# Splitting the exact top-256 selection of an encoder layer between VectorE and GpSimd

## The chip, the core and the metric

One core of a Trainium2 chip runs the whole layer as one program. TensorE (PE) does the matrix products, VectorE (DVE) and ScalarE (ACT) the work on their results, GpSimd (POOL) work on SBUF alone, and SyncE (SP) starts transfers. Each engine takes its own instructions in order; semaphores are all that ties one engine to another. The metric is the device time of one execution in microseconds (us), the median of several.

## The reference, cut to what matters

The layer has a band attention (group A), a sparse attention (group B) and a feed-forward part. Group B scores every key for every query and lets each query attend to its 256 best keys; among equal scores the key of the lower index wins, as `top_k` has it.

```
score = einsum('bth,bths->bts', wi, relu(einsum('bthd,bsd->bths', qi, ki)))
score = where(admissible, score, NEG)
_, sel = top_k(score, 256)           # per query
# attention of group B over keys sel, with a relative bias
```

## The kernel before

The 1024 prompt tokens are eight tiles of 128 queries (t = 0 to 7); the 32 new tokens are tile 8, the sample. Tiles 0 and 1 have no more than 256 keys, so a selection is needed for t = 2 to 8, over `width_b(t)` = 128(t+1) keys (384 to 1024), and 1056 for the sample.

**Finding the limits.** In the projections and the band attention, 24 bisections narrow a lower and an upper limit per query (`R_LO`, `R_HI`) around the 256th best score. VectorE counts for tiles 2 to 5 (line 679), ScalarE for 6 to 8 (line 721).

**Selecting.** `select` then turns a tile's scores into a mask that is 0 at the chosen keys and 1e30 elsewhere, in six parts on VectorE: keys above the upper limit and their number (689); how many are still needed (691) and the candidates between the limits (693); a running sum over the candidates (695, a scan); candidates whose running number is within the need (697); both kinds together (699); 0 or 1e30 (701).

**Where these parts stand.** Both attentions run over 36 pairs of heads (tile t, pair c), step s = 4t + c, with eight more steps in which the pipeline drains. In a step PE forms the scores of pair s (line 1120, "the QK product" below), transposes the weights of pair s-2 (1135) and multiplies older ones with the values (1106). VectorE adds the mask or bias to the two heads and takes a row minimum (1239, "the masks"); in the sparse attention an addition to PSUM precedes it (1233, "the bias addition"). ACT takes the exponential (1211), and ACT and VectorE copy transposes out of PSUM (1181). The QK product of step s waits for both masks of step s-1; the masks wait for it.

At the end of each VectorE step comes one *background step*, number x = x0 + s (`background_step`): bisections up to x = 72, then six parts for each tile. The band starts at x0 = 51. So tile 2 is selected in band steps 22 to 27, tile 8 in sparse steps 14 to 19; the band's eight drain steps carry background steps too.

**GpSimd.** Six steps after a tile's first pair a reciprocal of its row sums (1194) goes to DRAM and comes back spread over partitions; GpSimd multiplies the tile's output with it in place (1085, "the normalisation"). The band and the sparse attention are two blocks: no engine starts the second before all have ended the first.

Of the kernel before, what the change touches and what calls it, by code (L numbers as in the profile page):

```python
# [27 lines left out]
ALU = mybir.AluOpType  # L28
# [7 lines left out]
NT = SEQ // P + 1  # L36
# [4 lines left out]
TOPK = 256  # L41
# [6 lines left out]
BIG = 1e30  # L48
# [3 lines left out]
BISECTIONS = 24  # L52
# [14 lines left out]
R_LO, R_HI, R_MID, R_CNT, R_P, R_NP = 376, 384, 392, 400, 408, 416  # L67
# [25 lines left out]
def rows_of(t):  # L93
    return DEC if t == SAMPLE else P
# [11 lines left out]
def width_b(t):  # L106
    return PAST + DEC if t == SAMPLE else P * (t + 1)


def score_at(t):  # L110

    return SC + sum(width_b(s) for s in range(2, t))
# [525 lines left out]

def background_step(x):

    return ("bisect", x // 3, x % 3) if x <= 3 * BISECTIONS else ("select", 2 + (x - 3 * BISECTIONS - 1) // 6, (x - 3 * BISECTIONS - 1) % 6)


def searcher(nc, dve, T, ctx):

    bis, mid_ready, counted, links = ctx.bis, ctx.mid_ready, ctx.counted, ctx.links

    def link(ins_):

        links[0] += 1  # L650
        ins_.then_inc(bis, 1)
        dve.wait_ge(bis, links[0])

    def bisect(i, part):

        lo, hi, mid, cnt, p, np_ = (T(a, 7) for a in (R_LO, R_HI, R_MID, R_CNT, R_P, R_NP))
        if part == 0 and i > 0:
            dve.wait_ge(counted, len(ACT_COUNTS) * i)  # L660
            n_act = len(ACT_COUNTS)
            wide = T(R_CNT + 7 - n_act, n_act)
            link(nc.vector.scalar_tensor_tensor(wide, wide, -0.5, T(R_MIDCOUNT, n_act), ALU.mult, ALU.add))
            nc.vector.tensor_scalar(p, cnt, float(TOPK), None, ALU.is_ge).then_inc(bis, 1)
            links[0] += 1
            link(nc.vector.tensor_scalar(np_, cnt, float(TOPK), None, ALU.is_lt))
            nc.vector.copy_predicated(lo, p.bitcast(I32), mid).then_inc(bis, 1)
# [13 lines left out]

    def select(t, part):


        r, w = rows_of(t), width_b(t)
        x, sure, cand = T(score_at(t), w, r), T(SCR[0], w, r), T(SCR[1], w, r)
        need = T(R_NEED, 1, r)
        if part == 0:
            link(nc.vector.tensor_scalar(sure, x, T(R_HI + t - 2, 1, r), 0.0, ALU.is_gt, ALU.add, accum_out=T(R_NSURE, 1, r)))
        elif part == 1:  # L690
            nc.vector.tensor_scalar(need, T(R_NSURE, 1, r), -1.0, float(TOPK), ALU.mult, ALU.add).then_inc(bis, 1)
            links[0] += 1
            link(nc.vector.scalar_tensor_tensor(cand, x, T(R_LO + t - 2, 1, r), sure, ALU.is_ge, ALU.subtract))
        elif part == 2:
            link(nc.vector.tensor_tensor_scan(x, cand, cand, 0.0, ALU.add, ALU.max))
        elif part == 3:
            link(nc.vector.scalar_tensor_tensor(cand, x, need, cand, ALU.is_le, ALU.mult))
        elif part == 4:
            link(nc.vector.tensor_tensor(sure, sure, cand, ALU.add))
        elif part == 5:  # L700
            link(nc.vector.tensor_scalar(x, sure, -BIG, BIG, ALU.mult, ALU.add))

    def step(x):
        kind, i, part = background_step(x)
        if kind == "bisect":
            bisect(i, part)
        else:
            select(i, part)

    return step  # L710
# [14 lines left out]
def project(ctx, nc, ins, outs, sem, T, T3, B, view, ident, h_cut, w_cut, **_):  # L725
# [3 lines left out]
    ki_in, aux_turned, aux_read = sem("ki_in"), sem("aux_turned"), sem("aux_read")  # L729
    idx_mm, relu_done, acc_done, limits = sem("idx_mm"), sem("relu_done"), sem("acc_done"), sem("limits")  # L730
    ctx.bis, ctx.mid_ready, ctx.counted = sem("bis"), sem("mid_ready"), sem("counted")
    ctx.links = [0]
    w_in = ins["w_in"][0].rearrange("(t p) n -> p t n", p=P)
    ki_raw = score_at(SAMPLE)
# [192 lines left out]
PAIRS = [(t, c) for t in range(NT) for c in range(HEADS // 2)]  # L927
RT = 864
AUX_AT = 8
KB_RAW = BIAS_A + 2 * NTOK  # L930


# [22 lines left out]
def attention(band, ctx, nc, ins, outs, sem, T, T3, B, view, ident, d_rinv, d_strip_a, d_strip_b, **_):  # L955
# [17 lines left out]
    NBUF = len(pbuf)  # L973
    q_at = QA if band else QB
    x0 = ctx.searched
    LAST_X = 3 * BISECTIONS + 6 * (NT - 2)
    d_r = d_rinv[0 if band else 1]


# [48 lines left out]
    with nc.Block() as block:  # L1028
# [39 lines left out]
        @block.gpsimd  # L1068
        def _(pool):
            if band:  # L1070
                nc.gpsimd.memset(T(R_M01, 256), 0.0).then_inc(edge_done, 1)
                pool.wait_ge(edge_done, 1)
                nc.gpsimd.memset(T(R_M01 + 192, 64, 64), BIG).then_inc(edge_done, 1)
                for i, lo, hi in ((0, 0, 2), (1, 2, HEADS)):
                    pool.wait_ge(bias_in[i], 16)
                    pool.wait_ge(edge_done, 2 + 2 * i)
                    nc.gpsimd.memset(T3(BIAS_A, HEADS, 640)[0:64, lo:hi, 576:640], BIG).then_inc(edge_done, 1)
                    pool.wait_ge(edge_done, 3 + 2 * i)
                    nc.gpsimd.memset(T3(BIAS_A, HEADS, 640)[64:128, lo:hi, 0:64], BIG).then_inc(edge_done, 1)
            for t in range(NT):  # L1080
                r = rows_of(t)
                pool.wait_ge(rinv_in, 32 * t + 32)
                pool.wait_ge(o_read, t + 1)
                o = view(T(q_at + P * t, 1), [[NTOK, 4], [1, r]])
                nc.gpsimd.tensor_tensor(o, o, view(T(BC, 1), [[P, 4], [1, r]]), ALU.mult).then_inc(normed, 1)
# [110 lines left out]
        @block.scalar  # L1196
        def _(act):
            def leave(t):

                r = rows_of(t)  # L1200
                act.wait_ge(pv_mm, tile_group[t] + 1)
                nc.scalar.copy(view(T(q_at + P * t, 1), [[NTOK, 4], [1, r]]), view(B(7, 1), [[P, 4], [1, r]])).then_inc(o_read, 1)

            for s in range(steps):
                for u in ((2 * s - 2, 2 * s - 1) if 0 <= s - 1 < NP else ()):
                    t, c = PAIRS[u // 2]
                    r, w = rows_of(t), width(t)
                    act.wait_ge(masked, u + 1)
                    if u % 8 == 0 and t >= 2:
                        act.wait_ge(ring_mm, item_of[("R", t - 2, 0, 0)] + 1)  # L1210
                    nc.scalar.activation(T(pbuf[u % NBUF], w, r), T(pbuf[u % NBUF], w, r), ACT.Exp, bias=T(R_NM + u % 16, 1, r),
                                         scale=-1.0, accum_out=T(R_SUM + 8 * (t % 2) + u % 8, 1, r)).then_inc(exp_done, 1)
                for j in range(len(plan[s])):
                    if reader[first[s] + j] == "a":
                        kind, u = plan[s][j][:2]
                        for t in range(NT):
                            if kind == "T" and u % 2 == 0 and tile_group[t] + PV_LAG + 1 == t_seq[first[s] + j] // 2:
                                leave(t)
                        read_item(act, "a", first[s] + j)
                if s == NP + LAG:  # L1220
                    leave(SAMPLE)
                if x0 + s <= LAST_X:
                    act_count(nc, act, T, ctx, x0 + s)

        @block.vector
        def _(dve):
# [15 lines left out]
            for s in range(steps):  # L1242
                if s < NP:
# [8 lines left out]
                    for u in (2 * s, 2 * s + 1):  # L1252
# [3 lines left out]
                        if band:  # L1256
                            if s < 2:
                                dve.wait_ge(edge_done, 4 + 2 * s)
                            other = T(BIAS_A + 640 * h + (0 if t == SAMPLE else first_key(t) - (P * t - WIN)), w, r)
                        else:  # L1260
                            dve.wait_ge(part, ready)
                            other = T(R_M01 + P * (1 - t), w) if t < 2 else T(score_at(t), main, r)
                        nm = T(R_NM + u % 16, 1, r)
                        if main == w:
# [12 lines left out]
                for j in range(len(plan[s])):  # L1277
                    if reader[first[s] + j] == "v" and plan[s][j][0] != "X":
                        read_item(dve, "v", first[s] + j)
                if x0 + s <= LAST_X:  # L1280
                    step(x0 + s)
    ctx.searched = x0 + steps

# [614 lines left out]
```

## Time and profile before

| | us |
|---|---|
| median of 3 runs (1729.9 to 1732.46) | 1732.3 |
| the profiled execution, its own time | 1729.48 |
| span of its trace, first to last instruction | 1727.7 |
| PE busy in the span | 1540.9 (89%) |
| DVE busy | 763.1 (44%) |
| ACT busy | 635.7 (37%) |
| POOL busy | 167.4 (10%) |

The busy shares are means over stages that have different limits. The band attention lies at about 446 to 614 us of the span, the sparse attention from 614.9 us on. Times of rows are us from the span's start; PE runs at 2.4 GHz where its granted clock reads 1.00 and at 1.2 GHz where it reads 0.50.

### The profile page before, as it was taken

Reading aid. Unit: us, or ns where it says so; the run is one execution under the profiler, and the core shown is the slowest. Engines: PE = TensorE matmul, PEld = TensorE weight load, DVE = VectorE, ACT = ScalarE, POOL = GpSimd, SP = SyncE. Lnnn points to the kernel's source line nnn. Section 1 sums busy time; section 2 is a strip of 40 time slices with the busy share of each in tenths; the row PEclk is TensorE's granted clock in tenths of the full one; section 3 lists DMA queues with packets and bytes.
Section 4 is the critical chain, followed back from the end, with each engine's and each line's share of the span. In section 5 each row is a group of like instructions: output and inputs, shape, how many; then the busy total and the mean of one; then the engine's idle time right before and its main releaser. Section 6 shows DMA issues by size and latency. Waiting matters only on the chain. (4 is left out here: it accounts for less than half of the span.)

```text
span 1727.7 us, 24006 instructions
## 1 busy us (share of the span) xinstructions
PE 1540.9 (89%) x9370; PEld 1287.8 (75%) x9370; DVE 763.1 (44%) x1501; ACT 635.7 (37%) x1254; POOL 167.4 (10%) x156
## 2 busy tenths in 40 slices
PE   2699799998688868986997999999999999999997
PEld 0476685688455535654785999999999998887876
DVE  2411238888677788643563111111111113455454
ACT  3210235576676546753443111111111112443432
POOL 2131110112000000001121000000000001011020
PEclk9899899999789969986998999999999999999999
DMA  9377310011301020004322111111111113644442
GB/s 310 142 268 238 87 32 24 19 44 31 139 14 40 20 45 20 14 7 143 112 85 68 49 43 42 49 49 37 48 49 49 40 45 121 226 135 133 149 143 90
DMA packets 116325, 146.80 MB, mean 85 GB/s; under 512 B 15616, under 2 KB 91728, under 8 KB 114160
## 3 DMA queue, kind: packets, MB, share of 16 engines
q1 hardware_dynamic: 114384, 140.70, 25.2%
q0 software_dynamic: 1856, 4.98, 0.9%
q8 instruction: 52, 0.85, 0.2%
q14 instruction: 33, 0.27, 0.1%
HBM read 128.61 MB, written 19.02 MB: 85 GB/s over the span
## 5 line engine op out<-in xcount | busy, mean ns | idle before, releaser
L1602 PE MATMUL ps<-h_hi,w_hi 128*128 128x352 f32 x1056 | 340.8, 323 | 4.7 <-DVE w_lo L1642 4.7
L1602 PE MATMUL ps<-h_lo,w_hi 128*128 128x352 f32 x1056 | 341.9, 324 | 0.0
L1602 PE MATMUL ps<-h_hi,w_lo 128*128 128x352 f32 x1056 | 341.6, 323 | 0.0
L1602 PEld LDWEIGHTS ps<-h_hi,w_hi 128*128 128x128 f32 x1056 | 199.2, 189 | 4.8 <-DVE w_lo L1642 4.8
L1602 PEld LDWEIGHTS ps<-h_hi,w_lo 128*128 128x128 f32 x1056 | 199.2, 189 | 0.0
L1602 PEld LDWEIGHTS ps<-h_lo,w_hi 128*128 128x128 f32 x1056 | 199.1, 189 | 0.0
L1642 DVE TENSOR_TENSOR w_lo<-raw_weights,w_hi 128x1024 fp32r<-128x1024 f32 x44 | 53.7, 1222 | 235.9 <-ACT w_hi L1616 235.9
L909 PE MATMUL ps<-h_hi,wb_hi 128*128 128x352 f32 x384 | 128.1, 334 | 20.2 <-ACT queries L798 9.6
L1740 PE MATMUL ps<-w_hi,a_hi 128*128 128x512 f32 x352 | 137.7, 391 | 3.9 <-DVE a_lo L1552 3.7
L1740 PE MATMUL ps<-w_hi,a_lo 128*128 128x512 f32 x352 | 137.0, 389 | 0.0
L1740 PE MATMUL ps<-w_lo,a_hi 128*128 128x512 f32 x352 | 137.0, 389 | 0.0
L909 PE MATMUL ps<-h_lo,wb_hi 128*128 128x352 f32 x384 | 124.4, 324 | 0.0
L909 PE MATMUL ps<-h_hi,wb_lo 128*128 128x352 f32 x384 | 124.4, 324 | 0.0
L1616 ACT CAST w_hi<-raw_weights 128x1024 fp32r<-128x1024 f32 x44 | 46.3, 1054 | 199.8 <-PE ps L1602 199.0
L1648 DVE TENSOR_TENSOR hidden<-silu_gate,ps 128x352 f32 (+1 forms) x66 | 30.5, 517 | 183.4 <-PE ps L1602 183.4
L1623 ACT ACTIVATE silu_gate<-ps 128x352 f32<-128x352 f32 x66 | 25.9, 465 | 232.3 <-PE ps L1602 232.3
L909 PEld LDWEIGHTS ps<-h_hi,wb_hi 128*128 128x128 f32 x384 | 72.6, 189 | 36.6 <-issue 24.4
L721 ACT ACTIVATE scores<-scores,small 128x896 f32<-128x896 f32 (+2 forms) x72 | 80.8, 1122 | 36.9 <-DVE small L674 34.0
L1740 PEld LDWEIGHTS ps<-w_hi,a_hi 128*128 128x128 f32 x352 | 66.0, 188 | 20.0 <-DVE a_lo L1552 6.4
L679 DVE TENSOR_SCALAR_CACHE_REDUCE scores<-scores,small 128x384 f32<-128x384 f32 (+1 forms) x96 | 77.6, 808 | 2.6
L1740 PEld LDWEIGHTS ps<-w_hi,a_lo 128*128 128x128 f32 x352 | 66.1, 188 | 13.8
L1740 PEld LDWEIGHTS ps<-w_lo,a_hi 128*128 128x128 f32 x352 | 66.1, 188 | 13.6
(221 smaller groups left out, 2688.8 us busy)
## 6 DMA issues: line engine op xcount, KB each, us to landing
front_work<-in_w_ada SPq DMA_DIRECT2D x24, 1024.0 KB, 7.0
raw_more<-in_w_down SPq DMA_DIRECT2D x34, 512.0 KB, 3.4
raw_weights<-in_w_down SPq DMA_DIRECT2D x32, 512.0 KB, 3.2
raw_weights<-in_w_gate SPq DMA_DIRECT2D x22, 512.0 KB, 3.7
raw_weights<-in_w_up SPq DMA_DIRECT2D x22, 512.0 KB, 3.8
w_raw<-in_w_in SPq DMA_DIRECT2D x32, 256.0 KB, 2.9
values_keys<-in_x_prompt SPq DMA_DIRECT2D x4, 1024.0 KB, 17.0
attention_work<-scratch_rinv SPq DMA_DIRECT2D x32, 128.0 KB, 3.1
```

The costliest lines, as they stand in the source:

```text
L679: link(nc.vector.tensor_scalar(T(SCR[t % 2], w, r), T(score_at(t), w, r), T(R_MID + t - 2, 1, r), 0.0, ALU.is_ge, ALU.add, accum_out=T(R_C ...
L721: nc.scalar.activation(T(COUNT_JUNK, w, r), T(score_at(t), w, r), ACT.Sign, bias=T(R_MID + t - 2, 1, r), scale=-1.0, accum_out=T(R_CNT + t ...
L909: mm = nc.tensor.matmul(B(c, CH), w_cut[n % 2][a][:, P * k:P * k + P], h_cut[b][:, at:at + CH], start=(half == 0 and k == 0 and i == 0), s ...
L1602: mm = nc.tensor.matmul(B(3 * i + c, CH), cut[i][a][:, P * k:P * k + P], h[:, NTOK * k + CH * c:NTOK * k + CH * (c + 1)], start=(k == 0 an ...
L1616: nc.scalar.copy(cut[i][0][:, :], raw_of(i)).then_inc(cut_hi[i], 1)
L1623: a = nc.scalar.activation(sg[:, CH * c:CH * (c + 1)], B(c, CH), ACT.Silu)
L1642: nc.vector.tensor_tensor(cut[i][1][:, :], raw_of(i), cut[i][0][:, :].bitcast(F32), ALU.subtract).then_inc(cut_lo[i], 1)
L1648: a = nc.vector.tensor_tensor(hidden[:, bass.ds(f * NTOK + CH * c, CH)], sg[:, CH * c:CH * (c + 1)], B(3 + c, CH), ALU.mult)
L1740: mm = nc.tensor.matmul(out, a_cut[a][:, at:at + P], w_cut[b][w][:, 512 * half:512 * half + 512], start=(f == 0 and c == 0), stop=(f == FT ...
```

## The change

VectorE keeps three operations a tile besides a one-column one: the *complement* of the sure keys with its count, the candidates, and the scan. GpSimd does four: the comparison with the need, its product with the candidates, the difference from the complement, and the scaling with 1e30. The two work arrays of a tile rotate through three buffers; `scanned` tells GpSimd that a tile's scan is done, and `selected` counts GpSimd's operations back to VectorE. VectorE waits on it before the first part (tile t-2 finished) and before the second part of tile t (tile t-1 finished), and before a sparse mask (its own tile finished). Three background steps a tile instead of six; the band carries 37 of them (s = 0 to 36), so that tiles 2 to 6 are scanned in the band and 7 and 8 in sparse steps 0 to 5. `SELECT_AFTER` lists the tiles that GpSimd finishes ahead of each normalisation.

```diff
-    return ("bisect", ...) if x <= 3 * BISECTIONS else ("select", 2 + (x - 3 * BISECTIONS - 1) // 6, (x - 3 * BISECTIONS - 1) % 6)
+    return ("bisect", ...) if x <= 3 * BISECTIONS else ("select", 2 + (x - 3 * BISECTIONS - 1) // 3, (x - 3 * BISECTIONS - 1) % 3)
+def select_buffers(t):
+    return [SCR[0], SCR[1], COUNT_JUNK][2 * t % 3], [SCR[0], SCR[1], COUNT_JUNK][(2 * t + 1) % 3]
...
+            if t >= 4:
+                dve.wait_ge(ctx.selected, 4 * (t - 3))
+            link(nc.vector.tensor_scalar(not_sure, x, T(R_HI + t - 2, 1, r), 0.0, ALU.is_le, ALU.add, accum_out=T(R_NSURE, 1, r)))
+            link(nc.vector.tensor_scalar(need, T(R_NSURE, 1, r), 1.0, float(TOPK - w), ALU.mult, ALU.add))
         elif part == 1:
+            if t >= 3:
+                dve.wait_ge(ctx.selected, 4 * (t - 2))
+            link(nc.vector.scalar_tensor_tensor(cand, x, T(R_LO + t - 2, 1, r), not_sure, ALU.is_ge, ALU.mult))
         elif part == 2:
+            nc.vector.tensor_tensor_scan(x, cand, cand, 0.0, ALU.add, ALU.max).then_inc(ctx.scanned, 1)
...
+SELECT_AFTER = (((), (), (), (), (), (2, 3), (4,), (5,), (6,)), ((7,), (8,), (), (), (), (), (), (), ()))
...
+    BACKGROUND = len(PAIRS) + 1 if band else steps
+    LAST_X = 3 * BISECTIONS + 3 * (NT - 2)
...
+            def finish_selection(t):
+                pool.wait_ge(ctx.scanned, t - 1)
+                nc.gpsimd.tensor_scalar(x, x, T(R_NEED + t, 1, r), None, ALU.is_le).then_inc(ctx.selected, 1)
+                pool.wait_ge(ctx.selected, 4 * t - 7)
+                nc.gpsimd.tensor_tensor(cand, x, cand, ALU.mult).then_inc(ctx.selected, 1)
+                pool.wait_ge(ctx.selected, 4 * t - 6)
+                nc.gpsimd.tensor_tensor(x, not_sure, cand, ALU.subtract).then_inc(ctx.selected, 1)
+                pool.wait_ge(ctx.selected, 4 * t - 5)
+                nc.gpsimd.tensor_scalar(x, x, BIG, None, ALU.mult).then_inc(ctx.selected, 1)
             for t in range(NT):
+                for t2 in SELECT_AFTER[0 if band else 1][t]:
+                    finish_selection(t2)
...
+                            if t >= 2:
+                                dve.wait_ge(ctx.selected, 4 * (t - 1))
...
-                if x0 + s <= LAST_X:
+                if s < BACKGROUND and x0 + s <= LAST_X:
                     step(x0 + s)
-    ctx.searched = x0 + steps
+    ctx.searched = x0 + BACKGROUND
```

GpSimd's queue at the end of the band and the start of the sparse attention was this (a branch ends and opens a block; `queries` is the normalisation):

```order
L1085 TENSOR_TENSOR queries<-queries,attention_work 128x4x128 [waits o_read_a,rinv_in_a] x8
L1085 TENSOR_TENSOR queries<-queries,attention_work 128x4x32 [waits o_read_a,rinv_in_a]
L1028 UNCONDITIONAL_BRANCH
L1068 UNCONDITIONAL_BRANCH [waits barrier_Pool_Activation_PE_DVE_SP_gather]
L1085 TENSOR_TENSOR queries<-queries,attention_work 128x4x128 [waits o_read_b,rinv_in_b] x8
```

and is now this, from the normalisation of tile 7 on (line numbers of the changed kernel):

```order
L1108 TENSOR_TENSOR queries<-queries,attention_work 128x4x128 [waits o_read_a,rinv_in_a]
L1093 TENSOR_SCALAR scores<-scores,small 128x896 [waits scanned]
L1095 TENSOR_TENSOR scores<-scores 128x896 [waits selected]
L1097 TENSOR_TENSOR scores<-scores 128x896 [waits selected]
L1099 TENSOR_SCALAR scores<-scores 128x896 [waits selected]
L1108 TENSOR_TENSOR queries<-queries,attention_work 128x4x32 [waits o_read_a,rinv_in_a]
L1034 UNCONDITIONAL_BRANCH
L1074 UNCONDITIONAL_BRANCH [waits barrier_Pool_Activation_PE_DVE_SP_gather]
L1093 TENSOR_SCALAR scores<-scores,small 128x1024 [waits scanned]
L1095 TENSOR_TENSOR scores<-scores 128x1024 [waits selected]
L1097 TENSOR_TENSOR scores<-scores 128x1024 [waits selected]
L1099 TENSOR_SCALAR scores<-scores 128x1024 [waits selected]
```

The four operations of tile 6 now stand before the last normalisation of the band, and those of tile 7 before the first of the sparse attention.

VectorE's queue in the band's drain steps was this, after the last reciprocal:

```order
L1194 RECIPROCAL small<-ps 8x32
L699 TENSOR_TENSOR scores<-scores 128x640
L701 TENSOR_SCALAR scores<-scores 128x640
L689 TENSOR_SCALAR scores,small<-scores,small 128x768
L691 TENSOR_SCALAR small<-small 128x1
L693 SCALAR_TENSOR_TENSOR scores<-scores,small 128x768
L695 SCALAR_TENSOR_TENSOR scores<-scores 128x768
L697 SCALAR_TENSOR_TENSOR scores<-scores,small 128x768
L1028 UNCONDITIONAL_BRANCH
```

and is now this, from the second part of tile 6 on (704 is the scan):

```order
L702 SCALAR_TENSOR_TENSOR scores<-scores,small 128x896
L1204 COPY values_keys<-ps 128x4x32
L1208 COPY attention_work<-ps 32x32
L704 SCALAR_TENSOR_TENSOR scores<-scores 128x896
L1204 COPY values_keys<-ps 128x4x32
L1208 COPY values_keys<-ps 32x32
L1217 RECIPROCAL small<-ps 8x32
L1034 UNCONDITIONAL_BRANCH
```

Nothing of the selection is left behind the last reciprocal; tile 6, the wider one, has taken the place of tile 4 ahead of it.

## Rows read from the trace of the kernel before

**Rows 1.** Waits of PE, 615 to 640 us: who for whom, total us, times, longest.
```profile
PE ps L1120 <- DVE small L1239: 7.3, 8, 1.3
```
**Rows 2.** The same, 640 to 686 us.
```profile
PE ps L1120 <- DVE small L1239: 8.3, 10, 2.1
```
**Rows 3.** Timeline of PE in the band: start, us, operation, [idle before <- releaser].
```profile
557.47 1.35 PE L1120 MATMUL ps<-scores,queries 64*128 64x512 f32 x8 [0.45 <-DVE small L1239]
```
**Rows 4.** Timeline of DVE in the band, the same step.
```profile
558.14 0.61 DVE L697 SCALAR_TENSOR_TENSOR scores<-scores,small 128x384 f32<-128x384 f32 x1
...
561.17 0.82 DVE L1239 CUSTOM_DVE_ANT_0 attention_work<-ps,attention_work 128x640 f32<-128x640 f32 x1 [1.37 <-PE ps L1135]
```
**Rows 5.** Timeline of DVE at the end of the band.
```profile
599.24 0.95 DVE L1194 RECIPROCAL small<-ps 8x128 f32<-8x128 f32 x1 [0.27 <-PE ps L1162]
...
607.80 0.34 DVE L1194 RECIPROCAL small<-ps 8x32 f32<-8x32 f32 x1
...
613.35 1.03 DVE L697 SCALAR_TENSOR_TENSOR scores<-scores,small 128x768 f32<-128x768 f32 x1
```
**Rows 6.** Timeline of POOL at the end of the band.
```profile
605.35 1.36 POOL L1085 TENSOR_TENSOR queries<-queries,attention_work 128x512 f32<-128x512 f32 x1 [16.17 <-DMA attention_work<-scratch_rinv]
612.56 1.00 POOL L1085 TENSOR_TENSOR queries<-queries,attention_work 128x128 f32<-128x128 f32 x1 [5.85 <-DMA attention_work<-scratch_rinv]
```
**Rows 7.** PE in the sparse attention: QK of steps 0, 1, 7, 11, 19.
```profile
614.91 0.80 PE L1120 MATMUL ps<-values_keys,queries 64*128 64x128 f32 x4 [6.52 <-PEq L1028]
616.84 0.80 PE L1120 MATMUL ps<-values_keys,queries 64*128 64x128 f32 x4 [1.14 <-DVE small L1239]
...
632.99 1.23 PE L1120 MATMUL ps<-values_keys,queries 64*128 64x256 f32 x4
...
646.24 0.92 PE L1120 MATMUL ps<-values_keys,queries 64*128 64x384 f32 x4 [0.29 <-DVE small L1239]
...
680.46 1.35 PE L1120 MATMUL ps<-values_keys,queries 64*128 64x512 f32 x8
```
**Rows 8.** DVE: bias additions of steps 1, 7, 11, 19, and tile 7.
```profile
617.76 0.50 DVE L1233 TENSOR_TENSOR ps<-ps,attention_work 128x128 f32<-128x128 f32 x2
...
635.02 0.76 DVE L1233 TENSOR_TENSOR ps<-ps,attention_work 128x256 f32<-128x256 f32 x2
...
639.67 1.28 DVE L689 TENSOR_SCALAR_CACHE_REDUCE scores<-scores,small 128x1024 f32<-128x1024 f32 x1
...
642.92 1.28 DVE L693 SCALAR_TENSOR_TENSOR scores<-scores,small 128x1024 f32<-128x1024 f32 x1
...
646.97 2.21 DVE L695 TENSOR_TENSOR_SCAN scores<-scores 128x1024 f32<-128x1024 f32 x1
...
649.22 0.76 DVE L1233 TENSOR_TENSOR ps<-ps,attention_work 128x256 f32<-128x256 f32 x2
...
682.66 0.76 DVE L1233 TENSOR_TENSOR ps<-ps,attention_work 128x256 f32<-128x256 f32 x2
```
**Rows 9.** Groups of POOL instructions, whole span: busy us, mean ns, idle before.
```profile
L1861 POOL TENSOR_TENSOR result_work<-result_work 128x1024 f32<-128x1024 f32 x5 | 15.6, 3129 | 10.3 <-DVE result_work L1817 10.3
...
L1495 POOL TENSOR_TENSOR out_work<-out_work 128x1024 f32<-128x1024 f32 x1 | 2.4, 2380 | 9.0 <-DMA out_work<-in_g_mix_post 9.0
...
L1071 POOL MEMSET small<- 128x256 f32 x1 | 0.3, 312 | 11.0 <-POOLq L763 11.0
L365 POOL TENSOR_SCALAR_AFFINE_SELECT small<-small 128x128 f32<-128x128 f32 x1 | 0.3, 294 | 0.2 <-POOL small L363 0.2
```
**Rows 10.** Timeline of POOL: a normalisation in the band.
```profile
568.87 1.28 POOL L1085 TENSOR_TENSOR queries<-queries,attention_work 128x512 f32<-128x512 f32 x1 [17.69 <-DMA attention_work<-scratch_rinv]
```
**Rows 11.** Timeline of DVE beside it.
```profile
568.94 0.82 DVE L1239 CUSTOM_DVE_ANT_0 attention_work<-ps,attention_work 128x640 f32<-128x640 f32 x1 [0.48 <-DVE scores L701]
```
**Rows 12.** Stretches: PE, PEld, DVE, ACT, POOL busy us, granted clock, DMA share, GB/s.
```profile
630.00:635.00 5.00, 5.00 (x22) 2.64 (x22) 4.30 (x9) 2.55 (x11) 0.00 (x0) 0.53 0.00 1
...
650.00:655.00 5.00, 3.78 (x18) 2.27 (x20) 4.22 (x10) 2.98 (x8) 1.27 (x1) 0.68 0.14 42
```

More of the change, by code:

```diff
@@ L639, in background_step @@
 def background_step(x):
-    return ("bisect", x // 3, x % 3) if x <= 3 * BISECTIONS else ("select", 2 + (x - 3 * BISECTIONS - 1) // 6, (x - 3 * BISECTIONS - 1) % 6)
+    return ("bisect", x // 3, x % 3) if x <= 3 * BISECTIONS else ("select", 2 + (x - 3 * BISECTIONS - 1) // 3, (x - 3 * BISECTIONS - 1) % 3)
+def select_buffers(t):
+    return [SCR[0], SCR[1], COUNT_JUNK][2 * t % 3], [SCR[0], SCR[1], COUNT_JUNK][(2 * t + 1) % 3]
 def searcher(nc, dve, T, ctx):
@@ L685, in select @@
         r, w = rows_of(t), width_b(t)
-        x, sure, cand = T(score_at(t), w, r), T(SCR[0], w, r), T(SCR[1], w, r)
-        need = T(R_NEED, 1, r)
+        open_at, cand_at = select_buffers(t)
+        x, not_sure, cand = T(score_at(t), w, r), T(open_at, w, r), T(cand_at, w, r)
+        need = T(R_NEED + t, 1, r)
         if part == 0:
-            link(nc.vector.tensor_scalar(sure, x, T(R_HI + t - 2, 1, r), 0.0, ALU.is_gt, ALU.add, accum_out=T(R_NSURE, 1, r)))
+            if t >= 4:
+                dve.wait_ge(ctx.selected, 4 * (t - 3))
+            link(nc.vector.tensor_scalar(not_sure, x, T(R_HI + t - 2, 1, r), 0.0, ALU.is_le, ALU.add, accum_out=T(R_NSURE, 1, r)))
+            link(nc.vector.tensor_scalar(need, T(R_NSURE, 1, r), 1.0, float(TOPK - w), ALU.mult, ALU.add))
         elif part == 1:
-            nc.vector.tensor_scalar(need, T(R_NSURE, 1, r), -1.0, float(TOPK), ALU.mult, ALU.add).then_inc(bis, 1)
-            links[0] += 1
-            link(nc.vector.scalar_tensor_tensor(cand, x, T(R_LO + t - 2, 1, r), sure, ALU.is_ge, ALU.subtract))
+            if t >= 3:
+                dve.wait_ge(ctx.selected, 4 * (t - 2))
+            link(nc.vector.scalar_tensor_tensor(cand, x, T(R_LO + t - 2, 1, r), not_sure, ALU.is_ge, ALU.mult))
         elif part == 2:
[L695 to L701, printed above, removed]
+            nc.vector.tensor_tensor_scan(x, cand, cand, 0.0, ALU.add, ALU.max).then_inc(ctx.scanned, 1)
     def step(x):
@@ L731, in project @@
     ctx.bis, ctx.mid_ready, ctx.counted = sem("bis"), sem("mid_ready"), sem("counted")
+    ctx.scanned, ctx.selected = sem("scanned"), sem("selected")
     ctx.links = [0]
@@ L975, in attention @@
     x0 = ctx.searched
-    LAST_X = 3 * BISECTIONS + 6 * (NT - 2)
+    BACKGROUND = len(PAIRS) + 1 if band else steps
+    LAST_X = 3 * BISECTIONS + 3 * (NT - 2)
     d_r = d_rinv[0 if band else 1]
@@ L1079, in _ @@
                     nc.gpsimd.memset(T3(BIAS_A, HEADS, 640)[64:128, lo:hi, 0:64], BIG).then_inc(edge_done, 1)
+            def finish_selection(t):
+                r, w = rows_of(t), width_b(t)
+                open_at, cand_at = select_buffers(t)
+                x, not_sure, cand = T(score_at(t), w, r), T(open_at, w, r), T(cand_at, w, r)
+                pool.wait_ge(ctx.scanned, t - 1)
[6 more added lines that the diff above has]
+                nc.gpsimd.tensor_scalar(x, x, BIG, None, ALU.mult).then_inc(ctx.selected, 1)
             for t in range(NT):
+                for t2 in SELECT_AFTER[0 if band else 1][t]:
+                    finish_selection(t2)
                 r = rows_of(t)
@@ L1279, in _ @@
                         read_item(dve, "v", first[s] + j)
-                if x0 + s <= LAST_X:
+                if s < BACKGROUND and x0 + s <= LAST_X:
                     step(x0 + s)
-    ctx.searched = x0 + steps
+    ctx.searched = x0 + BACKGROUND
 def load_gu(sp, ins, raw, i, f):
```

## The prediction

> **What bounds the kernel now.** I read the page first: PE is busy 89% of the span, so a change on VectorE and GpSimd counts only where PE waits. The waits of PE come next. In the sparse attention it waits for VectorE's masks 8 times in 615 to 640 us, 7.3 us in all, and 10 times in 640 to 686 us, 8.3 us [rows 1, 2]; these are the steps that carry selection parts. The timelines of both engines show why, and three places differ.
>
> In the band PE sets the pace. A QK product waits 0.45 us for the second mask [rows 3]; that mask sat idle 1.37 us until PE's transposition freed its buffer, and the selection part at 558.14 (0.61 us) lies before the first mask [rows 4]. A part there may grow or vanish by more than a microsecond at no cost.
>
> At the band's end VectorE sets it. Its last selection part ends at 613.35 + 1.03 = 614.38 [rows 5], GpSimd's last normalisation at 613.56 [rows 6]. PE, idle for 6.52 us, starts the next block at 614.91 [rows 7].
>
> In the sparse steps VectorE and PE alternate: QK, bias addition, masks, next QK. What VectorE does between the masks and the next bias addition is hidden under the QK product: in step 1 this runs from 616.84 to 617.64 and the bias addition starts at 617.76 [rows 7, 8], 0.12 us behind it. So about 1.0 us of background part is free, 1.4 us where the QK takes 1.23 us [rows 7].
>
> **GpSimd's price.** Finishing a tile is two operations with two inputs, two with one, and four waits on itself. Two inputs: 2.38 us for 1024 columns, 1.28 us for 512 [rows 9, 10], so 2.1 for 896 and 1.8 for 768. One input: the trace has none. The nearest rows are a memset, 0.312 us for 256 columns, which in proportion is 1.25 us for 1024 (0.9 if a third of it is start-up), and an affine select, 0.294 us for 128, in proportion 2.35 us with start-up counted eight times [rows 9]. I take 1.3, near the memset as the longer of the two; the ends are 0.9 and, from the dearest group, 3.13 [rows 9]. A wait behind a finished instruction costs some 0.05 us (scan over at 649.18, next start 649.22 [rows 8]), so 0.3 for four with a margin. Tile 7: 2 x 2.38 + 2 x 1.3 + 0.3 = 7.7 us. Tile 6 (896): 6.8. Tile 5 (768): 6.0.
>
> The Trainium skill (GPSIMD Engine Reference, Engine selection) says that one-input operations run roughly at line rate on GpSimd and two-input ones at about half VectorE's speed. By its clock that is an estimate of 0.85 us for 1024 columns, and finishing tile 7 would take 6.8 us; no row here shows it.
>
> **The band.** Up to step 31 the shorter selection is hidden as the longer one was: nothing. GpSimd's tiles 2 to 4 delay normalisations by up to 5 us. Behind those, SP's next step needs the normalisation only at the next tile's reciprocal, some 18 us on (568.87 and 605.35 are two normalisations apart [rows 6, 10]): nothing.
>
> At the end the parts are those of wider tiles. The reciprocal of tile 7 (599.24 [rows 5]) comes 0.3 us late, behind the scan of tile 5. After it stand the first part of tile 6 (1.28 x 896/1024 from rows 8, and 0.3 for count and need), two masks of 0.7 (0.82 for 640 columns [rows 4], here 544) and copies: 603.5. The second part of tile 6 waits for tile 5 to be finished. Two masks and two copies lie between tile 5's scan and the reciprocal, so the scan ends at about 597.5, and 597.5 + 6.0 = 603.5: no wait, and no margin. Second part, copies and scan end at 607.2. The normalisation of tile 7 (605.35 before [rows 6]) ends at 607.0. Tile 6 is finished at 607.2 + 6.8 = 614.0, and the last normalisation, queued behind it, takes at most 1.00 [rows 6]: 615.0. Its data are there sooner (4.76 us from reciprocal to normalisation [rows 5, 6], so 612.9). Against 614.38: **+0.7**.
>
> **Sparse steps 0 to 5.** They now carry the three parts of tiles 7 and 8, priced by rows 8, less the cover.
> - Step 0: 1.28 + 0.3 - 1.0 = 0.6. Step 1: 1.28 - 1.0 = 0.3. Step 2, the scan: 2.21 - 1.0 = 1.2. Step 3: 1.6 - 1.4 = 0.2.
> - Step 4: the second part of tile 8 writes a buffer that tile 7 still uses, and waits until it is finished. Since the scan VectorE has done the bias addition and masks of step 3 (1.0, as from 615.83, 0.12 behind the first QK, to the second QK at 616.84 [rows 7]), the first part of tile 8 (1.6) and those of step 4 (an estimate of 1.7, twice the columns): 4.3 of GpSimd's 7.7 us. It waits 3.4 us, with the bias addition and masks of step 5 queued behind it and PE's QK of step 6 behind those: 3.4 + 1.3 - 1.4 = 3.3.
> - Step 5, the scan: 2.3 - 1.4 = 0.9.
>
> Together 6.5 us. The old parts in those steps, of tiles 5 and 6, cost 0.8 by the same prices: the first part of 896 columns 0.2 over its cover, the scan 0.6. So **+5.7**.
>
> **Sparse steps 7 to 19** carry nothing now. The gain is what the bias additions started late: step 7, 635.02 - (632.99 + 1.23) - 0.12 = 0.7; step 11, behind a reciprocal and the scan of tile 7, 649.22 - 647.16 - 0.12 = 1.9; step 19, 682.66 - 681.81 - 0.12 = 0.7 [rows 7, 8]. Seven steps have such a lateness, 5.2 us in all; the other starts waited for the QK itself, and the reciprocals fit under it. **-5.2**. The rest of PE's 15.6 us of waiting is the bias addition and masks, which stay.
>
> PE's clock I cost at nothing. PE ran at 1.2 GHz until it had been busy all of 630 to 635 us (granted clock 0.53 there), and fell again in 650 to 655 (0.68) after the scan of step 11 had left PE idle for 2.1 us [rows 2, 12]. The wait of step 4 puts the rise a step or two later, 0.3 to 0.4 us a step; the second fall should not come, which saves as much.
>
> Sum: 0.7 + 5.7 - 5.2 = **+1.2 us**. The profiled execution took 1729.48 us and would take 1730.7. The median of the runs lies 2.8 us above it; on that I predict **1733.5 us**. The measurement can tell about 0.2%, 3.5 us, from no change: this is none.
>
> **Rivals.**
> *GpSimd's one-input operations cost as much as its two-input ones.* Tile 7 then takes 9.8 us (+2.1), tile 5 7.6 (+1.6, all of it a wait ahead of tile 6's second part), tile 6 8.8 (+2.0): +5.7 on the sum, 1739.2 us, slower by 0.4%. The sum grows 5.3 us for each microsecond of that price, so it leaves the 3.5 us band from about 1.7 us for 1024 columns. For it: the affine select's 2.35 in proportion. Against: that one is short, and the memset's row.
>
> *GpSimd and VectorE keep each other out of SBUF.* The group at 3.13 us instead of 2.38 for the same shape [rows 9] stands beside VectorE operations with two SBUF inputs. At 3.13 for all four, tile 7 takes 12.8 us (+5.1), tile 5 +3.7, tile 6 +4.4: 1746.7 us. Against: a normalisation kept its 1.28 us and a mask its 0.82 while they ran together [rows 10, 11], and the two-input parts of VectorE wait until GpSimd has finished the tile before. The Trainium skill (SBUF — State Buffer, Who interferes with whom) states this as a rule: a VectorE instruction with two SBUF inputs and a GpSimd instruction that reads SBUF exclude each other for the whole instruction. The trace agrees as far as 3.13 against 2.38 goes, and with the rule's exception for one SBUF input, since the mask's other input is PSUM.
>
> *PE gets back more than I count.* If half of the 15.6 us of waits went instead of my terms' balance, 1.2 - 7.8 = -6.6: 1725.7 us. For it: all those waits name VectorE's masks. Against: only seven bias additions started late, and without any wait in step 4 the sum would be about -2, for which tile 7 would have to be finished in 4.3 us; two two-input operations alone take 4.76.
>
> **Chances.** Forecast 0.61 (its own range 1729.5 to 1735.8), dear one-input operations 0.22, exclusion 0.05, more for PE 0.12. So faster 0.12, same 0.61, slower 0.27. The range leaves out the exclusion case and most of the last rival: 1728.5 to 1742.
>
> **What the new profile would show.** VectorE idle at sparse step 4 ahead of the second part of tile 8, released by GpSimd, about 3.4 us; two-input operations of 2.4 us on GpSimd for 1024 columns and one-input ones of 1.3; the band closed by GpSimd's last normalisation near 615; the bias addition of step 6 some 6 us later after the block's start than before, that of step 20 within 1 us of before; no part of the selection in steps 6 to 19. I am wrong if one-input operations exceed 1.7 us, if masks or GpSimd's operations are longer beside each other, or if the clock stays at 1.2 GHz past step 10.

## The result and the profile after

The changed kernel took 1738.91 us (median of 7 runs, 1737.54 to 1742.13), the kernel before, run beside it, 1731.62 us. The ratio is **1.0048, 95% interval 1.0036 to 1.0061**: half a per cent slower, and clear of 1, where the forecast was 1733.5 us and no change that can be measured. The profiled execution took 1737.85 us with a span of 1736.1, 8.4 us more than before.

Where do the 8.4 us lie? Two marks near the change can be found in every trace: SP's store of the reciprocals, one a tile and block. The first pair of rows is of the kernel before (tile 4's store in the band, the sample's in the sparse attention), the second of the kernel after; columns are start, us, operation.

```profile
544.81 0.27 SPq L1057 DMA_DIRECT2D scratch_rinv<-small  x1
...
794.76 0.27 SPq L1057 DMA_DIRECT2D scratch_rinv<-small  x1
```
```profile
542.40 0.27 SPq L1063 DMA_DIRECT2D scratch_rinv<-small  x1
...
801.69 0.27 SPq L1063 DMA_DIRECT2D scratch_rinv<-small  x1
```

Between them stands the first QK product of the sparse attention, 614.91 before [rows 7]. In the timeline of PE after, this and the one of step 6:

```profile
618.64 0.80 PE L1143 MATMUL ps<-values_keys,queries 64*128 64x128 f32 x4 [8.38 <-PEq L1034]
...
641.24 1.23 PE L1143 MATMUL ps<-values_keys,queries 64*128 64x256 f32 x4 [7.10 <-DVE small L1262]
```

From tile 4's store to the first QK ("the band's end" below) it was 614.91 - 544.81 = 70.10 us and is now 76.24: **+6.1**. From there to the sample's store ("the sparse part") it was 179.85 and is now 183.05: **+3.2**. What comes before tile 4's store differs between any two executions: from the band's first store to tile 4's, with the same bisections, the profiled executions of this study show 70.1 to 75.3 us, so nothing is read from it.

Both losses begin on GpSimd. Its timeline after, from tile 5 to the end of tile 7 ([rows 6] are its normalisations before):

```profile
595.25 2.21 POOL L1093 TENSOR_SCALAR scores<-scores,small 128x768 f32<-128x768 f32 x1 [4.78 <-DVE scores L704]
...
601.33 2.13 POOL L1099 TENSOR_SCALAR scores<-scores 128x768 f32<-128x768 f32 x1
603.55 1.26 POOL L1108 TENSOR_TENSOR queries<-queries,attention_work 128x512 f32<-128x512 f32 x1
608.38 2.53 POOL L1093 TENSOR_SCALAR scores<-scores,small 128x896 f32<-128x896 f32 x1 [3.57 <-DVE scores L704]
...
617.84 0.45 POOL L1108 TENSOR_TENSOR queries<-queries,attention_work 128x128 f32<-128x128 f32 x1
627.56 2.85 POOL L1093 TENSOR_SCALAR scores<-scores,small 128x1024 f32<-128x1024 f32 x1 [9.27 <-DVE scores L704]
630.49 2.35 POOL L1095 TENSOR_TENSOR scores<-scores 128x1024 f32<-128x1024 f32 x1
632.92 2.34 POOL L1097 TENSOR_TENSOR scores<-scores 128x1024 f32<-128x1024 f32 x1
635.35 2.77 POOL L1099 TENSOR_SCALAR scores<-scores 128x1024 f32<-128x1024 f32 x1
```

The two-input operations cost what [rows 9] said (2.35 against 2.38). The one-input ones (`TENSOR_SCALAR`) are the dear ones, 2.85 and 2.77 us. Tile 7 takes from 627.56 to 638.12, 10.6 us. The last normalisation of the band, kept behind tile 6, ends at 618.29, and the next block opens 0.35 us later. VectorE's timeline after shows the second parts of tiles 5, 6 and 8 (that of tile 5 is stretched, that of tile 6 waits and is stretched, that of tile 8 waits), then the bias additions of steps 6 and 20.

```profile
589.16 2.13 DVE L702 SCALAR_TENSOR_TENSOR scores<-scores,small 128x768 f32<-128x768 f32 x1
...
603.50 2.25 DVE L702 SCALAR_TENSOR_TENSOR scores<-scores,small 128x896 f32<-128x896 f32 x1 [2.70 <-POOL scores L1099]
...
638.16 1.30 DVE L702 SCALAR_TENSOR_TENSOR scores<-scores,small 32x1056 f32<-32x1056 f32 x1 [6.54 <-POOL scores L1099]
...
643.37 0.72 DVE L1256 TENSOR_TENSOR ps<-ps,attention_work 128x256 f32<-128x256 f32 x2
...
694.12 0.77 DVE L1256 TENSOR_TENSOR ps<-ps,attention_work 128x256 f32<-128x256 f32 x2 [1.80 <-PE ps L1143]
```

Rows of before for the same two bias additions:

```profile
631.20 0.77 DVE L1233 TENSOR_TENSOR ps<-ps,attention_work 128x256 f32<-128x256 f32 x2 [0.34 <-PE ps L1120]
...
686.88 0.76 DVE L1233 TENSOR_TENSOR ps<-ps,attention_work 128x256 f32<-128x256 f32 x2 [1.12 <-PE ps L1120]
```

Counted from the block's first QK, step 6 comes 24.7 us in instead of 16.3 (+8.4), step 20 75.5 instead of 72.0 (+3.5). So steps 6 to 19 give 4.9 us back, as [rows 8] had promised, and steps 0 to 5 take 8.4. PE's waits after, 600 to 720 us, against [rows 1, 2]: 14 instead of 18 for the masks, but one of 7.1 us among them.

```profile
PE ps L1143 <- DVE small L1262: 16.8, 14, 7.1
PE ps L1143 <- PEq L1034: 8.4, 1, 8.4
```

Stretches after (columns as in [rows 12]): PE does nothing in 635 to 640 us, and its clock stays at 1.2 GHz until it has been busy again.

```profile
635.00:640.00 5.00, 0.00 (x0) 0.00 (x0) 1.80 (x3) 0.00 (x0) 3.04 (x2) 0.50 0.00 0
645.00:650.00 5.00, 4.81 (x18) 2.35 (x19) 2.63 (x10) 3.08 (x11) 0.00 (x0) 0.50 0.17 52
650.00:655.00 5.00, 5.00 (x32) 3.17 (x30) 2.44 (x9) 2.83 (x9) 4.07 (x2) 0.66 0.02 5
```

### The profile page after: what moved, and what is told of

Its sections match the earlier page's. It is cut to its first block and busy times, and to the rows that moved or that the text cites. A ratio compares the mean times of both kernels' runs of the same rounds, so it can differ in the third digit from the quotient of the medians.

```text
span 1736.1 us, 24000 instructions
## 1 busy us (share of the span) xinstructions
PE 1540.7 (89%) x9370; PEld 1287.0 (74%) x9370; DVE 750.9 (43%) x1480; ACT 635.3 (37%) x1254; POOL 222.4 (13%) x184
```

## The experiments

Each is an edit of the changed kernel; in the cuts of the edits, `...` marks what is left out. The table has the two lengths defined above, each kernel's read in its own profiled execution, and the ratio of the timed runs to the kernel before.

| kernel | band's end, us | sparse part, us | ratio, 95% interval |
|---|---|---|---|
| before | 70.10 | 179.85 | 1 |
| changed | 76.24 | 183.05 | 1.0048 (1.0036 to 1.0061) |
| one column | 68.56 | 176.58 | 0.9952 (0.9935 to 0.9969) |
| price as predicted | 71.03 | 179.49 | 1.0001 (0.9986 to 1.0017) |
| tile 8's own buffers | 76.24 | 177.59 | 1.0012 (0.9997 to 1.0028) |
| tile 6 later | 72.46 | 184.32 | 1.0034 (1.0019 to 1.0049) |
| no wait | 68.77 | 177.60 | 0.9968 (0.9954 to 0.9982) |
| steps 20 on, waits kept | 76.26 | 184.04 | 1.0034 (1.0021 to 1.0048) |
| steps 20 on, no wait | 68.75 | 174.02 | **0.9944** (0.9927 to 0.9962) |

**Is it GpSimd's time at all? One column.** The edit is in `finish_selection`, GpSimd's four operations.

```diff
-  x, not_sure, cand = T(score_at(t), w, r), T(open_at, w, r), T(cand_at, w, r)
+  x, not_sure, cand = T(score_at(t), 1, r), T(open_at, 1, r), T(cand_at, 1, r)
```

> The four GpSimd operations of each tile work on one column instead of the tile's width; order, waits and VectorE's parts stay as in the changed kernel. Left out: the masks of the selection beyond the first key. Theory 1 (the price of GpSimd's finishing, 10.4 us for tile 7, paid in the wait of sparse step 4 and ahead of the band's last normalisation): both vanish, the band ends about 1 us sooner than in the kernel before, steps 0 to 5 cost 3 us instead of 8.4, steps 7 to 19 still give back 5: about 3 to 4 us faster than before, ratio 0.998. Theory 2 (the loss is VectorE's own: three full parts packed into six sparse steps, and PE left at 1.2 GHz behind them): still slower than before, ratio 1.002 or more. Theory 3 (GpSimd and VectorE shut each other out of SBUF): as theory 1 on time, but the second parts of tiles 5 and 6 (2.13 and 2.25 us beside a normalisation in the changed kernel) stay at 2.1 or more, since the normalisations still run.

The ratio is 0.9952: with all instructions and all handshakes in place, and the durations gone, the split is faster than before. VectorE waits for GpSimd in no selection part. The gain is more than expected (0.998); the two lengths are 4.8 us shorter than before, and the rest of the 8 us that the ratio stands for isn't placed. The second parts of tiles 5 and 6 are no longer stretched (1.00 and 1.13 us), so the third theory falls as put; but the conflict between the engines stays and moves to the normalisation. VectorE's second parts and a scan, then the normalisation beside that scan:

```profile
594.05 1.00 DVE L702 SCALAR_TENSOR_TENSOR scores<-scores,small 128x768 f32<-128x768 f32 x1
...
605.59 1.13 DVE L702 SCALAR_TENSOR_TENSOR scores<-scores,small 128x896 f32<-128x896 f32 x1
...
607.48 2.02 DVE L704 TENSOR_TENSOR_SCAN scores<-scores 128x896 f32<-128x896 f32 x1
```
```profile
607.87 2.69 POOL L1108 TENSOR_TENSOR queries<-queries,attention_work 128x512 f32<-128x512 f32 x1 [6.60 <-DMA attention_work<-scratch_rinv]
```

**The predicted price, made true.** Two fifths of the columns bring the one-input operations to the 1.3 us that the sum had used.

```diff
+  part = T(score_at(t), 2 * w // 5, r)
...
-  nc.gpsimd.tensor_scalar(x, x, T(R_NEED + t, 1, r), None, ALU.is_le)
+  nc.gpsimd.tensor_scalar(part, part, T(R_NEED + t, 1, r), None, ALU.is_le)
...
-  nc.gpsimd.tensor_scalar(x, x, BIG, None, ALU.mult)
+  nc.gpsimd.tensor_scalar(part, part, BIG, None, ALU.mult)
```

> The changed kernel, but GpSimd's two one-input operations of each tile run over two fifths of the tile's columns (so the mask of the other three fifths is left wrong), which brings them to about the price that the prediction gave them: 1.3 us for a tile of 1024 columns, where 2.8 was measured, and 7.7 us for the four operations of tile 7. Theory 1 (the prediction failed in this price alone): the time comes to the predicted sum, a ratio of 1.0007 to the kernel before, with some 3.4 us of waiting in step 4 of the sparse part and none or under 1 us in the band. Theory 2 (the price and the stretch of VectorE's second part beside the normalisation, which the prediction didn't have): the second parts of tiles 5 and 6 still take 2.1 to 2.3 us if they start with a normalisation, and the ratio is 1.001 to 1.002. Rival (the price matters little, and the split itself with its handshakes costs): 1.003 to 1.005.

GpSimd's tile 7, and VectorE's second parts of tiles 5, 6 and 8:

```profile
621.04 1.33 POOL L1094 TENSOR_SCALAR scores<-scores,small 128x409 f32<-128x409 f32 x1 [9.27 <-DVE scores L704]
622.45 2.35 POOL L1096 TENSOR_TENSOR scores<-scores 128x1024 f32<-128x1024 f32 x1
624.88 2.35 POOL L1098 TENSOR_TENSOR scores<-scores 128x1024 f32<-128x1024 f32 x1
627.32 1.25 POOL L1100 TENSOR_SCALAR scores<-scores 128x409 f32<-128x409 f32 x1
```
```profile
587.77 1.00 DVE L702 SCALAR_TENSOR_TENSOR scores<-scores,small 128x768 f32<-128x768 f32 x1
...
599.81 1.15 DVE L702 SCALAR_TENSOR_TENSOR scores<-scores,small 128x896 f32<-128x896 f32 x1 [0.43 <-POOL scores L1100]
...
628.61 1.31 DVE L702 SCALAR_TENSOR_TENSOR scores<-scores,small 32x1056 f32<-32x1056 f32 x1 [3.51 <-POOL scores L1100]
```

Tile 7 takes 7.5 us (predicted 7.7), the wait of step 4 is 3.51 (predicted 3.4), the band's end is 0.9 longer than before (predicted 0.7), the sparse part 0.4 shorter (predicted 5.7 - 5.2 = 0.5 longer), and the ratio is 1.0001 (predicted 1.0007). Theory 1 holds as far as the time can tell. Theory 2 falls as put: with the lower price the second parts take 1.00 and 1.15 us, since the normalisations no longer start with them. That stretch in the changed kernel came of the price. Another one is left, which no term of the sum had: the normalisation ahead of tile 6 now starts beside VectorE's scan and holds up tile 6 on GpSimd.

```profile
601.46 2.02 DVE L704 TENSOR_TENSOR_SCAN scores<-scores 128x896 f32<-128x896 f32 x1
```
```profile
601.48 3.07 POOL L1109 TENSOR_TENSOR queries<-queries,attention_work 128x512 f32<-128x512 f32 x1 [1.71 <-DMA attention_work<-scratch_rinv]
604.53 1.19 POOL L1094 TENSOR_SCALAR scores<-scores,small 128x358 f32<-128x358 f32 x1
```

Tile 6 starts 1.0 us behind the end of its scan, and VectorE waits 0.43 us for tile 5; the last normalisation takes 0.46 us where up to 1.00 was allowed. So the agreement at the band's end (0.9 against 0.7) is in part one of terms that cancel.

**Is it the form?** One run for a profile only. GpSimd fills one column with the constant, once, in the band's block.

```diff
+  pool.wait_ge(edge_done, 6)
+  nc.gpsimd.memset(T(R_BIG, 1), BIG).then_inc(edge_done, 1)
+  pool.wait_ge(edge_done, 7)
...
-  nc.gpsimd.tensor_scalar(x, x, BIG, None, ALU.mult)
+  nc.gpsimd.tensor_tensor(x, x, view(T(R_BIG, 1, r), [[0, w]]), ALU.mult)
```

> GpSimd's last operation of a tile (a product with one constant, one input, 2.77 us for 128x1024) is written as a product with a second input, one column read over and over. If it is the one-input form that is dear, it falls to the two-input price, 2.35 us for 128x1024 and 2.07 for 128x896, and VectorE's wait in step 4 of the sparse part falls by 0.4 us to about 6.1. If the place in the chain or the product is what is dear (the first operation of the four, a comparison, is dear too), it stays at 2.8. The time should not tell the two apart: at most 1 us of 1739.

```profile
628.09 2.84 POOL L1097 TENSOR_SCALAR scores<-scores,small 128x1024 f32<-128x1024 f32 x1 [9.28 <-DVE scores L705]
631.01 2.35 POOL L1099 TENSOR_TENSOR scores<-scores 128x1024 f32<-128x1024 f32 x1
...
635.86 1.89 POOL L1103 TENSOR_TENSOR scores<-scores,small 128x1024 f32<-128x1024 f32 x1
```

The same product on the same data falls from 2.77 to 1.89 us: even below the expected 2.35. So reading one column over and over is cheaper than a second array, and for the product it is the form `TENSOR_SCALAR` that is dear. The comparison, the other `TENSOR_SCALAR`, was not tried in another form. VectorE's wait in step 4 falls from 6.54 to 5.64 us, by the 0.9 that the operation gained. The time, 1735.31 us once, decides nothing.

**Which of the two waits?** First only the sparse one is taken away: tile 8 gets work arrays that no one else uses, and its first and second part no longer wait for tiles 6 and 7.

```diff
 def select_buffers(t):
+    if t == SAMPLE:
+        return PBUF, PBUF + NTOK
...
-            if t >= 4:
+            if 4 <= t < SAMPLE:
...
-            if t >= 3:
+            if 3 <= t < SAMPLE:
```

> Tile 8's two work arrays get buffers of their own, so that its parts in sparse steps 3 and 4 wait for no other tile; nothing else changes. Theory 1: the wait of 6.5 us ahead of its second part goes, the bias addition of step 6 starts about 6 us sooner after the block's start, and steps 7 to 19 give back what they gave: 5.5 to 6.5 us faster than the changed kernel, ratio to before 1.001. Theory 2: the wait only moved time that PE's low clock would have cost anyway; under 3 us faster than the changed kernel, ratio 1.003 or more. GpSimd's operations keep their 2.8 and 2.35 us.

Measured 1.0012, as expected. The sparse part falls from 183.05 to 177.59, the band's end stays. The two engines now meet in the sparse steps: VectorE's scan of tile 8 and the GpSimd operation that ran into it.

```profile
634.58 2.78 DVE L706 TENSOR_TENSOR_SCAN scores<-attention_work 32x1056 f32<-32x1056 f32 x1
```
```profile
635.24 4.69 POOL L1101 TENSOR_SCALAR scores<-scores 128x1024 f32<-128x1024 f32 x1
```

The scan takes 2.78 instead of 2.34, the operation 4.69 instead of 2.77, against the expectation that GpSimd's operations keep their price. Even so it is cheaper than the wait.

Then only the band's end: tile 6 is finished in the sparse attention.

```diff
-SELECT_AFTER = (((), (), (), (), (), (2, 3), (4,), (5,), (6,)), ((7,), (8,), (), ...
+SELECT_AFTER = (((), (), (), (), (), (2, 3), (4,), (5,), ()), ((6, 7), (8,), (), ...
```

(tile 7's work arrays are moved, so that it need not wait for tile 6.)

> GpSimd finishes tile 6 at the start of the sparse block instead of ahead of the band's last normalisation; tile 7 gets buffers of its own so that it need not wait for that. The wait of tile 8 for tile 7 stays. Theory 1: the band's last normalisation starts when its data are there, 4.8 us behind the last reciprocal, and the band ends about 4 us sooner than in the changed kernel; the sparse wait stays at 6.5 to 7 us: ratio to before 1.0025. A rival (the band's end is late because VectorE waited 2.7 us for tile 5 and PE's last steps behind it): under 1.5 us gained, ratio 1.004.

Measured 1.0034, with the expected 1.0025 inside the interval. The band's end gains 3.8 us, but what is moved stands ahead of tile 7 on the same queue: VectorE's wait of step 4 grows from 6.54 to 7.45 us, and the sparse part takes 1.3 us more.

**Both, without any wait in the way.** Tiles 7 and 8 have work arrays of their own, tile 6 one of its two, and tile 6 is finished in the sparse attention. GpSimd does the same four operations on the same columns.

```diff
+    if t >= 6:
+        return {6: (SCR[0], KAC), 7: (PBUF, PBUF + NTOK), 8: (PBUF + 2 * NTOK, KA_OUT)}[t]
...
-            if t >= 4:
+            if 4 <= t < 7:
...
-            if t >= 3:
+            if 3 <= t < 6:
...
```

> Both edits at once, and tile 6's second array in a buffer of its own too: no part of VectorE waits for GpSimd at tiles 6, 7 and 8, and tile 6 is finished in the sparse block. GpSimd does all its operations at their full price. Theory 1: all that was lost to GpSimd's price goes though GpSimd is as slow as before; band end about 1 us sooner than before, sparse steps 0 to 5 plus 2.5, steps 7 to 19 minus 5: ratio to before 0.998, like the run with one column. If the price itself slows others (exclusion of VectorE's operations beside GpSimd's), it stays above the one-column run by over 3 us.

Measured 0.9968, faster than both kernels by more than the uncertainty. GpSimd's operations have not become shorter; beside VectorE's some take far longer than in the changed kernel (2.46 and 2.34 us for these two):

```profile
622.06 4.31 POOL L1101 TENSOR_SCALAR scores<-scores 128x896 f32<-128x896 f32 x1
...
631.82 4.28 POOL L1099 TENSOR_TENSOR scores<-attention_work 128x1024 f32<-128x1024 f32 x1
```

So what the changed kernel lost, it lost in the waits. What the durations still cost, the stretching included, is small: the two lengths together are 1.2 us longer than with one column. The ratios of the two kernels lie 2.8 us apart, uncertain by nearly 4, and can't say whether it is more.

**Where should VectorE's own parts stand?** Steps 0 to 5 have no room; from step 20 on PE ends last in a step. First with the waits of the changed kernel:

```diff
-SELECT_AFTER = (..., ((7,), (8,), (), (), (), (), (), (), ()))
+SELECT_AFTER = (..., ((), (), (), (), (), (7, 8), (), (), ()))
-                if s < BACKGROUND and x0 + s <= LAST_X:
-                    step(x0 + s)
+                x = x0 + s - (0 if band else 20)
+                if s < BACKGROUND and x0 <= x <= LAST_X:
+                    step(x)
```

> The changed kernel with its buffers and waits, and only VectorE's parts of tiles 7 and 8 moved to steps 20 to 25 of the sparse part. If the two places add up (the band's end costs some 6 us, steps 0 to 5 some 8): the band's end stays as in the changed kernel (76 us from the band's fifth store of reciprocals to the first logits of the sparse part, 70 before), the sparse part is as short as with the parts moved and no waits (174 us, 180 before), and the ratio is 0.9995 to 1.0005. If the waits cost the same in steps that TensorE bounds (tile 8's second part still waits some 7 us for GpSimd, and VectorE's next steps come late): 1.002 to 1.004.

The second case came true: 1.0034, and the sparse part is no shorter than in the changed kernel (184.04). The wait came along, and here it could not hide where PE has work either. VectorE's second part of tile 8, PE's QK of the step before and of the one behind it, and the stretches:

```profile
719.77 1.31 DVE L702 SCALAR_TENSOR_TENSOR scores<-scores,small 32x1056 f32<-32x1056 f32 x1 [7.05 <-POOL scores L1099]
```
```profile
712.77 1.77 PE L1143 MATMUL ps<-values_keys,queries 64*128 64x512 f32 x8
...
724.17 3.36 PE L1143 MATMUL ps<-values_keys,queries 64*128 64x512 f32 x8 [6.40 <-DVE small L1262]
```
```profile
710.00:720.00 10.00, 7.77 (x78) 5.30 (x76) 2.82 (x7) 5.50 (x12) 9.48 (x4) 1.00 0.00 0
720.00:730.00 10.00, 5.83 (x22) 3.40 (x24) 8.50 (x13) 3.28 (x6) 3.45 (x2) 0.51 0.00 0
```

PE stands still for 6.4 us, and afterwards its clock is down from 2.4 to 1.2 GHz (1.00, then 0.51), so that this QK takes 3.36 us where its neighbours take 1.77. The band's end stayed at 76.3, as expected.

With the work arrays of the kernel without waits, VectorE's parts in the same steps, and tile 6 finished at the start of the sparse attention:

```diff
+        return {6: (SCR[0], KAC), 7: (PBUF, PBUF + NTOK), 8: (PBUF + 2 * NTOK, KA_OUT)}[t]
...
-SELECT_AFTER = (((), (), (), (), (), (2, 3), (4,), (5,), (6,)), ((7,), (8,), (), ...
+SELECT_AFTER = (((), (), (), (), (), (2, 3), (4,), (5,), ()), ((6,), (), (), (), (), (7, 8), (), (), ()))
...
```

> The kernel without waits (own buffers for tiles 6 to 8, the last operations of tile 6 in the sparse part), and here VectorE's parts of tiles 7 and 8 come in steps 20 to 25 of the sparse part instead of 0 to 5, where TensorE ends last in every step. Theory 1 (the loss lies in steps 0 to 5 and at the band's end, where VectorE ends last or the block waits for GpSimd; operations on either engine beside steps that TensorE bounds cost nothing): the sparse part gains the 2 to 3 us that the parts still cost in steps 0 to 5, and the ratio to the kernel before is 0.995 to 0.996, below the 0.9968 of the kernel without waits. Theory 2 (what the change costs is the sharing of the SBUF by the two engines, wherever their operations meet): the operations only meet elsewhere, each stretched operation still delays a step, and the ratio stays at 0.997 or rises. Rival from the prediction (VectorE ends last in the late steps too, since only some 1.6 us of it are free there): 0.998.

Measured 0.9944 (median 1722.81 us against 1732.44), the fastest of all and a little below the expected 0.995; theory 1 holds. The sparse part is 174.02 us, 3.6 less than without waits. Against the kernel that keeps the waits in these very steps it is 10.0 us: the wait of 7.05 us and, argued rather than measured apart, what the lower clock behind it adds. The engines still stretch each other, as the second part of tile 8 shows (2.90 instead of 1.31), at little cost: PE waits 2.0 us for VectorE in 680 to 725 us, with the next step's work at hand. The intervals of the two kernels without waits overlap, so that the 0.24% between them is likely rather than certain. PE's clock, 0.53 and 0.68 in the stretches of [rows 12], stands at 2.4 GHz in the second of them.

```profile
701.12 2.90 DVE L704 SCALAR_TENSOR_TENSOR attention_work<-scores,small,attention_work 32x1056 f32<-32x1056 f32 x1
```
```profile
630.00:635.00 5.00, 4.17 (x25) 2.15 (x23) 3.77 (x13) 3.38 (x12) 0.00 (x0) 0.77 0.00 1
...
650.00:655.00 5.00, 4.30 (x33) 2.38 (x31) 2.76 (x8) 3.17 (x9) 0.43 (x1) 1.00 0.01 3
```

## Why the prediction was off, step by step

The mechanism was right, one term was mis-sized: **GpSimd's price for one input**. I took 1.3 us for 1024 columns, from a memset's row, and named 1.7 as the point from which the forecast fails; it is 2.8. Nearly all of the miss follows from it, and the run with the price made true comes out on the predicted sum. The measured time lies above the forecast's own range (1729.5 to 1735.8) and inside the wider one only because that was drawn wide enough for the first rival.

The trace of the kernel before had a nearer row than the memset, and I didn't use it: an addition on GpSimd that reads one array and, as second input, eight single columns, each read 128 times.

```profile
L1492 POOL TENSOR_TENSOR out_work<-out_work,small 128x1024 f32<-128x1024 f32 x8 | 15.2, 1899 | 0.0
```

Its 1.90 us is above the 1.7, and it is what the product with one column took later (1.89). By the slope of 5.3 us the sum would have come to some 4.4 us with it (an estimate), past the 3.5 that can be told from no change, though still short of what 2.8 gives.

Between the run with the price made true and the changed kernel the price differs by 1.5 us and the ratio by 0.0047, 8 us: some 5.4 us for each microsecond (uncertain by about 2, from the two intervals), where the first rival had worked out 5.3. That rival (one input as dear as two, 1739.2 us) is nearest to what happened. That its time is met within 0.3 us is partly luck: one input is dearer than two, and at 2.8 us its own slope gives some 1741.5.

- *The band up to step 31, nothing:* it holds. Tile 7's reciprocal store came 55.57 us after tile 4's instead of 55.40: 0.2 us late, 0.3 predicted. These steps hardly vary, 55.40 to 55.57 in all ten traces; what varies lies before them.
- *The band's end, +0.7:* it is +6.1. Tile 5 takes 8.2 us (595.25 to 603.46) instead of 6.0, and there was no margin: VectorE waits 2.70 us for it instead of none. Then GpSimd's next operation in line, the normalisation, and VectorE's freed part start in the same instant (603.55 and 603.50) and the part takes 2.25 us instead of 1.13: 1.1 that no term of the sum had. Tile 6 takes 9.4 us instead of 6.8. The normalisation behind it takes 0.45 where up to 1.00 was allowed. 2.7 + 1.1 + 2.6 - 0.6 = 5.8 to add, 5.4 measured.
- *Sparse steps 0 to 5, +5.7:* step 6 comes 8.4 us late. The wait of step 4 is 6.54 instead of 3.4 us, 3.1 more; the terms differ by 2.7. With the price made true step 6 came 5.4 us late (at 21.70 us from the first QK instead of 16.29).
- *Steps 7 to 19, -5.2:* 4.9 are regained between steps 6 and 20, right in size. It is a balance: the steps from 6 to 9 take 10.7 us instead of 9.8, those from 9 to 20 then 40.1 instead of 45.9. The cover was right too: the bias addition of step 20 waits for PE's QK.
- *The clock, nothing:* the second fall did not come, as predicted. The first rise comes in the stretch 650 to 655, by its 0.66 an estimated 15 us later after the block's start than before. Since the steps themselves are late, that is step 9 instead of step 7, the step or two that was said, and within the balance above.
- *Exclusion, a rival of 5%:* it exists, and not as I put it. I had held that VectorE's two-input parts wait until GpSimd has finished. They wait for one tile; the normalisation, or the next tile, is GpSimd's next work. The Trainium skill (SBUF — State Buffer, Who interferes with whom) has the rule, and the rows agree for parts with SBUF inputs only: 1.00 to 2.13 us for 128x768. But it adds about 1 us to the changed kernel, far from the 13 that the rival put on the sum, and the fastest kernel has more of it than the changed one.
- *The page's line rate:* the Trainium skill (GPSIMD Engine Reference, Engine selection) would have one-input operations at 0.85 us for 1024 columns, an estimate; the trace shows 2.77 to 2.85, three times that, and dearer than two inputs. The measurement decides.

What stays open is why `TENSOR_SCALAR` is dear: only one of its inputs is a full array, and so it is in the cheaper product with one column.

## What to carry to other kernels

An operation that the trace doesn't show on an engine is priced by the nearest form, and its risk by the slope of the sum. Here the point at which the forecast failed lay only 0.4 us above the chosen price, and the cheapest operation in the trace that read an array of that width on GpSimd already cost 1.9. When work is handed to a slower engine, look for the place where the faster one must take something back (a buffer in rotation, a block's end): the same four operations a tile made the kernel 7 us slower than before with two such places, and left it 6.6 us faster without them. Here a wait was not hidden by moving it to steps in which another engine is the bound; the work was.

## What the runs showed of the hardware

- GpSimd's `TENSOR_SCALAR` in fp32 is slower than its `TENSOR_TENSOR`: 2.77 to 2.85 us against 2.35 for 128x1024, and 0.22 to 0.31 against 0.19 for one column. A `TENSOR_TENSOR` whose second input is one column read repeatedly takes 1.89.
- VectorE's and GpSimd's operations on SBUF inputs stretched each other where they overlapped: a normalisation from 1.27 to 2.69 and 3.07 us beside a scan of 2.02, a `TENSOR_SCALAR` from 2.77 to 4.69, VectorE's second part of tile 8 from 1.31 to 2.90.
- After a stop of PE of 6.4 us that began at 2.4 GHz (granted clock 1.00) the clock was 1.2 GHz (0.51), and the next QK of the same size took 3.36 us instead of 1.77.
